# Query products split by token half, earlier index picking, and two expert-table pieces loaded ahead

**Profiler page.** One profiled execution on the slowest core, in us unless ns is written; L12 is line 12 of the kernel. 1 busy time (PEld: TensorE's weight loads), 2 busy tenths in 40 slices (PEclk: granted clock), 3 DMA queues, 4 the chain that ended last, 5 costly groups with the idle time before them and its releaser, 6 DMA issues.

```text
span 2137.1 us, 32229 instructions
## 1 busy us (share of the span) xinstructions
PE 2090.6 (98%) x13230; PEld 1879.6 (88%) x13230; DVE 1272.1 (60%) x2592; ACT 483.1 (23%) x1116; POOL 573.4 (27%) x452
## 2 busy tenths in 40 slices
PE   9998999999999999999999999999999999999999
PEld 6476788887678999999999998578999999999998
DVE  3876312125546897899444445654898889644444
ACT  3115300002431244443000002241224543100000
POOL 0000000000000175565333331000066655433332
PEclk9999999999999999999999999999999999999999
DMA  9641334344333699999999996324499999999997
GB/s 385 259 165 40 138 118 161 135 160 175 138 119 138 236 395 391 416 416 414 409 409 406 409 402 254 150 99 157 159 369 380 415 417 418 408 409 409 406 409 274
DMA packets 115565, 617.88 MB, mean 289 GB/s; under 512 B 10457, under 2 KB 11993, under 8 KB 96986
## 3 DMA queue, kind: packets, MB, share of 16 engines
q1 hardware_dynamic: 57402, 403.78, 47.9%
q0 software_dynamic: 57728, 209.94, 25.0%
q10 hardware_dynamic: 288, 2.10, 0.3%
HBM read 614.62 MB, written 1.15 MB: 288 GB/s over the span
## 4 chain that ended last, share of the span: by engine, by line
PE 66%; DMA 16%; DVE 14%; issue 2%; ACT 2%; SPq 0%; DVEq 0%; ACTq 0%
PE psum L465 64%; DMA arena<-in_peer_v 11%; DMA arena<-in_peer_u,small 4%; DVE arena L2281 3%; DVE arena L2290 2%; PE psum L525 1%; DVE arena L2218 1%; DVE arena L2216 1%; DVE arena L2308 1%; DVE arena L2245 1%; ACT arena L1490 1%; DMA arena<-in_w_mod 1%; DVE arena L2221 1%; DVE arena L2253 0%; DVE arena L2259 0%
## 5 line engine op out<-in xcount | busy, mean ns | idle before, releaser
L465 PE MATMUL psum<-arena 128*128 128x160 f32 (+5 forms) x6390 | 980.0, 315 | 22.0 <-DMA arena<-in_peer_v 10.8
L465 PEld LDWEIGHTS psum<-arena 128*128 128x128 f32 (+1 forms) x6390 | 900.8, 190 | 83.1 <-issue 27.6
L465 PE MATMUL psum<-HT,arena 128*128 128x152 f32 (+1 forms) x5472 | 844.6, 314 | 3.7 <-ACT HT L1311 3.2
L465 PEld LDWEIGHTS psum<-HT,arena 128*128 128x128 f32 x5472 | 793.6, 190 | 41.2 <-issue 5.7
L2333 DVE SCALAR_TENSOR_TENSOR arena<-arena,small 128x1024 f32<-128x1024 f32 x180 | 231.3, 1285 | 298.7 <-DMA arena<-in_peer_v,small 298.7
L2496 POOL DMA_INDIRECT arena<-in_peer_u,small x208 | 273.3, 1314 | 238.5 <-DVE small L2281 145.2
L2496 POOL DMA_INDIRECT arena<-in_peer_v,small x192 | 215.3, 1122 | 359.4 <-PE psum L465 238.7
L2281 DVE CUSTOM_DVE_ANT_0 arena<-arena 128x1024 f32<-128x1024 f32 x184 | 218.4, 1221 | 23.0 <-DMA arena<-in_peer_u,small 22.8
L2507 POOL TENSOR_TENSOR arena<-arena 128x512 f32<-128x512 f32 x12 | 15.5, 1289 | 725.9 <-ACT arena L1343 725.6
L465 PE MATMUL psum<-arena,HT 128*128 128x384 f32 (+3 forms) x544 | 193.1, 511 | 0.5 <-DVE HT L1951 0.5
L465 PEld LDWEIGHTS psum<-arena,HT 128*128 128x128 f32 x544 | 102.8, 191 | 81.3 <-issue 32.5
(11 more groups left out here) (261 smaller groups left out, 1128.9 us busy)
## 6 DMA issues: line engine op xcount, KB each, us to landing
arena<-in_peer_ut SPq DMA_DIRECT2D x64, 2048.0 KB, 10.6
arena<-in_peer_v SPq DMA_DIRECT2D x64, 2048.0 KB, 18.1
arena<-in_w_in SPq DMA_DIRECT2D x16, 1536.0 KB, 6.3
arena<-in_w_up SPq DMA_DIRECT2D x11, 2048.0 KB, 7.4
arena<-in_peer_wq SPq DMA_DIRECT2D x8, 2048.0 KB, 7.2
arena<-in_w_mod SPq DMA_DIRECT2D x6, 2048.0 KB, 13.9
arena<-in_w_out SPq DMA_DIRECT2D x6, 2048.0 KB, 7.3
arena<-in_w_down SPq DMA_DIRECT2D x11, 1024.0 KB, 4.9
```

The costliest lines, as they stand in the source:

```text
L465: return pe.matmul(o, a, b, start=start, stop=stop, skip_group_check=True)
```

**Starting point.**

| what | before |
|---|---|
| time of the profiled execution | 2138.88 us |
| its span | 2137.1 us |
| TensorE products busy | 2090.6 us (98%) |
| VectorE busy | 1272.1 us (60%) |
| ScalarE busy | 483.1 us (23%) |
| GpSimd busy | 573.4 us (27%) |
| chain that ended last | PE 66%, DMA 16%, DVE 14% |
| granted TensorE clock, mean | 0.997 |
| HBM read | 614.62 MB |
| transfers, 860 to 1003 us (scores with gates) | 416 GB/s |

**Task.**

```python
def peer_ffn(xn, wq, sub_keys, u_tab, v_tab):          # 8 heads, 2 x 128 keys, 16384 experts
    q = (xt @ wq).reshape(t, 8, 2, 128)
    scores = einsum('thcd,hcnd->thcn', q, sub_keys)
    sv, si = top_k(scores, 16)                          # per head, per half
    cand_s = sv[:, :, 0, :, None] + sv[:, :, 1, None, :]
    cand_i = si[:, :, 0, :, None] * 128 + si[:, :, 1, None, :]
    best_s, best_p = top_k(cand_s, 16)                  # over 256 candidates
    idx, gate = cand_i[best_p], softmax(best_s)
    act = einsum('td,thkd->thk', xb, u_tab[ib])
    return einsum('thk,thkd->td', gelu(act) * gb, v_tab[ib])
```

**Patch.** Queries are formed for 128 tokens at a time, tokens 128-255 first, with all 512 columns of a query tile in one bank; the scores of one job follow in the middle of the next. One query tile is loaded a second time, because three buffers hold the tiles. Indices are picked behind score pair 1. The first two pieces of `peer_ut` go to a place of their own, over four ring buffers and the scratch behind them, during the query stage; the first gathers are split to fit. VectorE's share of row products ahead of the gates, and the places of the small steps, are set anew.

```diff
-POOL_ROWS, SUM_LAG = 12, 9
-DOTS_BEFORE, DOTS_NUM, DOTS_DEN = 18, 9, 4
+POOL_ROWS, SUM_LAG = 12, 6
+DOTS_BEFORE, DOTS_NUM, DOTS_DEN = 38, 33, 20
-EXP_AFTER, SELECT_AFTER = 20, 22
+EXP_AFTER, SELECT_AFTER = 16, 18
+AHEAD = 2
+QUERY_ORDER = [(1, 0), (1, 1), (1, 2), (1, 3), (0, 1), (0, 2), (0, 3), (0, 0)]
...
+        ahead_at = a_at[0] - (RING - 4) * D
+        UA = [view(ahead_at + n * WSIZE, WSIZE) for n in range(AHEAD)]
...
-        IDX_AFTER = 5
-        SPREAD_AFTER = [0, 1, 20, 28, 35, 42, 49]
+        IDX_AFTER = 1
+        SPREAD_AFTER = [4, 5, 18, 23, 29, 38, 48]
... TensorE
-                for t in range(4):
-                    if t == 1:
-                        inverse_columns(2)
-                    tile, w = layer_weights("peer_wq_2", t * WSIZE, WSIZE)
-                    w = w.rearrange("p (k n) -> p k n", k=KC)
-                    for j in range(2):
-                        if j == 1:
-                            used_up.append(tile)
-                        channel_job(f"pq{2 * t + j}", w, XG, [j * 256, j * 256 + P], ...)
-                        if t == 0 and j == 0:
-                            added_sums("ls2", 2)
-                        if t:
-                            sub_scores(t - 1, 1 - j)
+                def queries_of(n):
+                    b, t = QUERY_ORDER[n]
+                    if n < 4 or t not in query_tiles:
+                        query_tiles[t] = query_tile(t)
+                    tile, w = query_tiles[t]
+                    ps = begin(f"pq{b}{t}")
+                    for j in range(4):
+                        for k in range(KC):
+                            if n == 0 and j == 0:
+                                pe.wait_ge(s("x_weighted"), since("x_weighted") + k + 1)
+                            last = mm(ps[:, j * P:(j + 1) * P], w[:, k, j * P:(j + 1) * P],
+                                      XG[:, k, b * P:(b + 1) * P], k == 0, k == KC - 1)
+                        if j == 1 and n:
+                            if n == 1:
+                                inverse_columns(2)
+                            sub_scores(*QUERY_ORDER[n - 1])
+                    if n == 0 or n >= 4:
+                        used_up.append(tile)
+                        del query_tiles[t]
+                    end(last, f"pq{b}{t}")
+                for n in range(8):
+                    queries_of(n)
+                    if n == 0:
+                        added_sums("ls2", 2)
+                sub_scores(*QUERY_ORDER[7])
...
                 def expert_scores(q):
+                    if q < AHEAD:
+                        pe.wait_ge(s(f"ahead_in{q}"), since(f"ahead_in{q}") + 16)
+                        w = UA[q]
+                    else:
+                        tile, w = weights(...)
... ScalarE: one copy of a query job's bank, then the scores of the job before
-                replicate(0)                 # now behind pair 3, by SPREAD_AFTER
... VectorE
                 for g in range(4):
+                    if g == 2:
+                        inverse_columns(2)
                     dve.tensor_tensor(HT[:, 2 * g:2 * g + 2, :], XG[:, 2 * g:2 * g + 2, :], ...)
-                inverse_columns(2)
...
                 def pick_indices():
+                    last_b, last_t = QUERY_ORDER[-1]
+                    jobs.wait_read(dve, f"sc{last_b}{last_t}")
... GpSimd
-                gathers("peer_u_2", 0, RING)
+                gathers("peer_u_2", 0, 2)
+                jobs.wait_read(pool, f"sc{QUERY_ORDER[7][0]}{QUERY_ORDER[7][1]}")
+                gathers("peer_u_2", 2, 2)
+                jobs.wait_full(pool, f"u{2 * AHEAD - 3}")
+                gathers("peer_u_2", 4, RING - 4)
... SyncE
+                    if n == first_query[layer] + 1:
+                        for q in range(AHEAD):
+                            at = (layer * XQ + q) * P
+                            load(UA[q], ins["peer_ut_2"][at:at + P, :], f"ahead_in{q}")
```

More of the change, by code:

```diff
@@ L124 @@
 COUNTS.update(dict.fromkeys(("onehot_raw", "onehot", "g_stored"), GBATCHES))
-COUNTS.update(sbk_ready=3, columns_in=16, layer_params_in=16, keys_in=16, l_squared=8, l_added=6, l_normed=4, x_weighted=KC, z_weighted=KC, mq_scaled=6, column_ready=2, l_inverse=2, sb_exp=3,
+COUNTS.update(sbk_ready=3, columns_in=16, layer_params_in=16, ahead_in0=16, ahead_in1=16, keys_in=16, l_squared=8, l_added=6, l_normed=4, x_weighted=KC, z_weighted=KC, mq_scaled=6, column_ready=2, l_inverse=2, sb_exp=3,
               idx_ready=4, idx_picked=1, chooser=2, replicated=SGROUPS, row_product=POOL_ROWS, row_summed=POOL_ROWS, searching=POOL_ROWS // 2, v_used=XQ - 1, row_acts=SGROUPS, mixed_acts=1, mixed_set=1,
@@ L358, in build @@
         LAYER_NAMES = (
-            "columns_in", "layer_params_in", "keys_in", "gate_in", "sb_wexp", "y2_done", "l_squared", "l_added", "l_rooted",
+            "columns_in", "layer_params_in", "ahead_in0", "ahead_in1", "keys_in", "gate_in", "sb_wexp", "y2_done", "l_squared", "l_added", "l_rooted",
             "l_normed", "x_weighted", "l_inverse", "column_ready", "z_weighted", "mq_scaled", "sbk_squared", "sbk_mean", "sbk_rooted", "sbk_ready", "sb_exp", "sb_spm", "sb_w",
@@ L389, in build @@
         block = ctx.enter_context(nc.Block())
-        loads, first_tile = [], []
+        loads, first_tile, first_query = [], [], []
         ITEMS = [("A", b, h) for b in range(TB) for h in (0, 2, 1, 3)] + \
@@ L992, in _, with sub_scores @@
                 pe.wait_ge(s("keys_in"), since("keys_in") + 16)
-                def sub_scores(t, b):
-                    jobs.wait_read(pe, f"pq{2 * t + 1}")
+                def sub_scores(b, t):
+                    jobs.wait_read(pe, f"pq{b}{t}")
                     name = f"sc{b}{t}"
@@ L1001, in sub_scores, with query_tile @@
                     end(last, name)
-                for t in range(4):
-                    if t == 1:
-                        inverse_columns(2)
+                first_query.append(len(loads))
+                query_tiles = {}
+                def query_tile(t):
                     tile, w = layer_weights("peer_wq_2", t * WSIZE, WSIZE)
-                    w = w.rearrange("p (k n) -> p k n", k=KC)
-                    for j in range(2):
-                        if j == 1:
-                            used_up.append(tile)
-                        channel_job(f"pq{2 * t + j}", w, XG, [j * 256, j * 256 + P],
-                                    ready=(s("x_weighted"), since("x_weighted")) if t == 0 and j == 0 else None)
-                        if t == 0 and j == 0:
-                            added_sums("ls2", 2)
-                        if t:
-                            sub_scores(t - 1, 1 - j)
@@ L1017, in _ @@
-                sub_scores(3, 1)
-                sub_scores(3, 0)
+                    return tile, w.rearrange("p (k n) -> p k n", k=KC)
+                def queries_of(n):
[18 more added lines that the diff above has]
+                    end(last, f"pq{b}{t}")
@@ L1019, in _ @@
+                for n in range(8):
[3 more added lines that the diff above has]
+                sub_scores(*QUERY_ORDER[7])
                 pe.wait_ge(s("l_normed"), since("l_normed") + 4)
                 def expert_scores(q):
-                    tile, w = weights(lambda layer: ins["peer_ut_2"][bass.ds(layer * (XQ * P) + q * P, P), :], WSIZE)
+                    if q < AHEAD:
+                        pe.wait_ge(s(f"ahead_in{q}"), since(f"ahead_in{q}") + 16)
+                        w = UA[q]
+                    else:
+                        tile, w = weights(lambda layer: ins["peer_ut_2"][bass.ds(layer * (XQ * P) + q * P, P), :], WSIZE)
@@ L1024, in expert_scores @@
                     w = w.rearrange("p (k n) -> p k n", k=KC)
                     for a in range(2):
-                        if a == 1:
+                        if a == 1 and q >= AHEAD:
                             used_up.append(tile)
@@ L1448, in sub_scores @@
                                    scale=RC[:, b:b + 1]).then_inc(free(name), 1)
[L1450 to L1460, removed]
+                for n, (b, t) in enumerate(QUERY_ORDER):
+                    copy_out(f"pq{b}{t}", QP[:, 4 * t:4 * t + 4, b * P:(b + 1) * P],
+                             bank(f"pq{b}{t}")[:, :].rearrange("p (a t) -> p a t", a=4))
+                    if n == 1:
+                        act.wait_ge(s("column_ready"), since("column_ready") + 2)
+                    if n:
+                        before_b, before_t = QUERY_ORDER[n - 1]
+                        sub_scores(before_t, before_b)
+                sub_scores(QUERY_ORDER[7][1], QUERY_ORDER[7][0])
                 def row_activations(g):
@@ L2511, in _ @@
                 add_squares(1)
-                jobs.wait_read(pool, "sc03")
+                jobs.wait_read(pool, "sc10")
                 pool.tensor_copy(CHOOSE[:, 0, :].rearrange("p (t j) -> p t j", j=MSLOTS),
@@ L2526, in row_product @@
```

(8 more changed lines are left out.)

**Estimate beforehand.** TensorE, busy in almost all of every expert-stage window, was taken to set the time. Per layer, +2 query, +15 stall and -8 returned waits make +9, over two layers +18: 2154 us, range 2122 to 2175.

**Effect.** Slower: a run takes 2.6% more time than it did.

The changed kernel took 2191.14 us (median of 4 runs, 2189.81 to 2201.49) against 2137.12 us before: the ratio is 1.0262, with a 95% interval of 1.0231 to 1.0292. It is 54 us slower.

A forecast was written before the change was run, and what follows sets the result against it.

The forecast's parts named there:

- Query products: Query stage: 512 instructions over 128 columns replace 256 over 256, costing 1 to 3 us more per layer.
- Search about 14 us earlier: Score stage: indices picked behind two score pairs instead of six, so the search for tokens 0 to 127 starts about 14 us earlier.
- 20 more products, 24 us: VectorE before the first one-hot: 20 more row products at 1.23 us each, 24 us, so it comes 10 us later at best.
- Another 5 to 10 us: 18 gathers behind the eight buffers: 9.4 MB beside two or three 2 MB table pieces, adding another 5 to 10 us.
- The stall: Score stage: ScalarE stands at pair 19, TensorE runs out of banks at pair 24; about 15 us per layer.
- 7 to 8 us per layer come back: Most of 2.6 us behind L1490 and 5.4 us for value pieces return, as transfers begin earlier and 4 MB load ahead.
- The strongest rival of the prediction: Gathers and row products fit in, no stall forms, returned waits less query cost give 2123 us; chance of faster 0.30.

**Why the prediction was right in its direction and wrong in its size.**

The prediction was 2154 us, at most 2175; the kernel takes 2191. Slower was forecast, and the cause it named is the one that the runs show: VectorE does 26 row products (one gathered set of expert rows times the tokens) instead of 6 before it makes the first one-hot, a selecting matrix for the gates. The setting counts 38 sets instead of 18, of which GpSimd multiplies 12. Every engine runs its program in order, so ScalarE, which scales the one-hot, stands 43.4 us at score pair 19 (one of the 64 steps that score two tiles of the dense table), and TensorE stands behind pair 23 for the next spread (ScalarE's copy of a token group for the row products). TensorE waits 32.6 us in the first layer and 31.7 us in the second, where before the change no wait was over 1.5 us in this stage.

The main cause is settled. With the row products and the spreads of token groups put back to their old places, and all else of the change kept, the kernel takes 2137.35 us, ratio 0.9993 to the kernel before. With those settings alone put into the kernel before it takes 2189.98 us (one run). So the whole loss lies in these two settings, which belong together in the program: a group's spread may come no earlier than the row products that free its buffer, and its own row products no earlier than the spread. With 30 sets ahead instead of 38 and a faster pace behind them, the first wait fell from 32.6 to 22.6 us, but 8.6 us of waits at later gates came in its place and the time stayed at 2190.28 us.

Point by point:

- **Query products, "1 to 3 us more per layer": right.** The query stage of the first layer took 66.4 us instead of 63.6; 512 instructions at 0.112 us replace 256 longer ones.
- **Search about 14 us earlier: right.** The first row product behind the search for the experts of tokens 0-127 came 15.5 us earlier, counted from the start of the query stage.
- **20 more products, 24 us: right.** From the first row product to the first one-hot it took 52.4 us instead of 9.9; without waits the difference is 25.0 us. Products stand 1.15 us apart where gathers lay ready and 1.28 us apart in the last twelve. Before, the one-hot had not waited for row products but 1.8 us for ScalarE (us, times, longest us):

```profile
DVE arena L2290 <- ACT arena L1147: 1.8, 1, 1.8
```

- **"Another 5 to 10 us" for gathers: mis-sized.** VectorE waited 19.4 us for these loads of 128 expert rows by index. With six to eight of them in flight beside the stream of 2 MB pieces of the dense table one took 19.3 us from issue to landing; once TensorE stood and the stream had ended, one took 7.9 us with as many in flight. From 808.5 to 828 us the stream's queue moved 4.29 MB and the gathers' queue 3.72; from 828 to 834 us only the gathers' queue moved data, 2.48 MB, at more than twice its rate before. Four pieces of the stream, 8.4 MB, moved between 790 and 828 us, where the prediction had counted two or three, in 27 us. When 18 of these gathers were cut to an eighth of their bytes, the wait of TensorE fell from 32.6 to 20.5 us. The Trainium skill, "DMA: Bandwidth & Descriptors", Queues, rings and completion order, says that each DMA engine takes turns between the queues that have work for it, a packet at a time; the trace agrees in so far as both queues moved data in the same stretch, about half each; that they change over at every packet no run here shows.
- **From one-hot to TensorE: left out of the sum.** First one-hot at 843.19, TensorE again at 848.82 us: 5.6 us for the one-hots, eight scalings, three held score pairs and the spread. TensorE too had to wait for these; before, it had waited only 1.4 us behind the first one-hot.
- **The stall, "about 15 us": this is the term that failed.** Counted from the start of the query stage, the first one-hot came 27.1 us later (-15.5 for the search, +25.0 for the products, +19.4 for the gathers, -1.8 for the wait that it had before). TensorE came to its stop at 170.6 us, just when the one-hot had come before (170.5), so all of the lateness was stall, and 5.6 us follow: 32.7 us, and 32.6 were measured. The place was missed too: TensorE was to run out of banks at pair 24, and it stopped behind pair 23 for the spread.
- **"7 to 8 us per layer come back": near, but by luck.** The value stage of the first layer, from the first value product to the first product of the next layer, fell from 293.4 to 289.5 us, and 2.6 us of waits for scaled one-hots went: 6.5 us. These waits were misread as waits for the first one-hot; they stood at later gates, between 914 and 1003 us. And without the stall the value stage takes 293.5 us, with early gathers and two pieces loaded ahead all the same; with the stall alone, in the kernel before with the two settings, it took 289.8 us. So transfers got ahead because TensorE stood still; early loading did not shorten that stage.

The sum, first layer: +2.8 in the query stage, +28.8 in the score stage (315.4 to 344.2 us: the stall and 2.6 us of slower clock, less 5.1 us of small waits that went, would be 30.1; the other 1.3 us stay open), -3.9 in the value stage: +27.7, twice that is 55 us, and 54 were measured.

The strongest rival of the prediction, that no stall forms and 2123 us result, would have failed too: with the stall removed, by the two settings put back, the kernel is level with the one before. The 15 us won by the early search end as idle time of VectorE (17.0 us) in front of a gate stage that still begins at pair 24.

A smaller cost hangs on the stall: TensorE's clock. In the windows of the changed kernel (us, TensorE busy, weight loads, VectorE, ScalarE, GpSimd, then granted clock, transfer share, GB/s) it stands at half behind the wait and comes back while the first pair runs.

```profile
816.00:842.00 26.00, 0.25 (x2) 0.02 (x1) 17.32 (x29) 0.00 (x0) 13.55 (x13) 0.58 1.02 409
842.00:848.00 6.00, 0.00 (x0) 0.00 (x0) 3.76 (x5) 3.64 (x13) 3.66 (x3) 0.50 1.02 408
850.00:856.00 6.00, 6.00 (x33) 6.00 (x32) 0.00 (x0) 1.08 (x2) 0.00 (x0) 0.66 0.04 16
856.00:862.00 6.00, 6.00 (x51) 6.00 (x50) 1.66 (x2) 2.95 (x7) 0.00 (x0) 1.00 0.00 0
```

0.50 is the level of 1.2 GHz, 1.00 that of 2.4. The first score pair after the wait took 6.01 us instead of 4.30, and the eight transposes ahead of it 1.97 instead of 1.04: 2.6 us in the first layer. In the second the same two took 5.24 and 1.97 us, 1.9 us more. The Trainium skill, "TensorE: Matmul & The Clock Gate", Part 1, says that the array falls to half its clock when it idles and must be kept busy to get it back; these rows agree.

**What to carry to other kernels.**

When work is moved ahead of a producer that another engine needs, add three terms to the producer's time: the work's own, the wait for its inputs at the rate that the other streams leave (here about half), and the way from the producer to the engine that stands. A stage that starts earlier is worth something only if the next fixed point, here the pair at which gates enter, moves with it. And test a bundle of structure and schedule constants crosswise, since here one half carried the whole loss and the other half was level.

**What was not expected of the hardware.**

A gather of 128 rows of 4 KB took 19.3 us to land beside the stream of table pieces and 7.9 us after the stream had stopped, while the windows show the transfer engines full in both cases (share 1.01 and 411 GB/s from 808.5 to 828 us, 1.03 and 411 GB/s from 828 to 842 us). Cutting the bytes of 18 gathers to an eighth did not take VectorE's waits for them to an eighth: 19.4 us became 8.7 us. GpSimd issued the cut gathers 1.15 us apart, hardly faster than full ones (1.24 to 1.28 us), and from 800 to 812 us the engines were as full as ever (share 1.01) at 258 GB/s; which of the two keeps up the rest of the wait no run shows.
